# Slots of seven products done five and two in a two-block transformer kernel, with the fourth weight sum in place

## The chip, the cores and the metric

The kernel runs on one core of one Trainium2 chip. The metric is the time of one execution on the device in microseconds (us), the lower the better. All data is float32. Each time is that of one launch that computes everything from inputs in the chip's memory.

## What is computed

The reference is two small transformer blocks in a row on one sequence of 256 tokens with 1024 features. What the change touches are the four feed-forward (FFN) sublayers of the first block:

```python
def swiglu(h, w_gu, w_down):
    gate, up = jnp.split(h @ w_gu, 2, axis=-1)
    return (jax.nn.silu(gate) * up) @ w_down

for layer in range(2):
    x = sublayer(x, ..., lambda h: swiglu(h, ffn_w_gu[layer, 0], ffn_w_down[layer, 0]), 0.5)
    x = sublayer(x, ..., gla_mixer if layer == 0 else mla_mixer, 1.0)
    x = sublayer(x, ..., lambda h: swiglu(h, ffn_w_gu[layer, 1], ffn_w_down[layer, 1]), 0.5)
```

`w_gu` is 1024 x 5632, `w_down` 2816 x 1024. Shifts, scales and gates of every sublayer ("modulation") are `silu(c) @ cond_w[layer] + cond_b[layer]`, a vector times a large matrix. The second block has a convolution mixer, an attention, and two "peer" layers that gather rows of big tables by index; these gathers are the second half of the time.

## The kernel before

**Stages.** The first half is a list of stages, numbered 0 to 7: ffn, gla, ffn, kv, ffn, mla, ffn, conv. So the FFN stages are 0, 2, 4 and 6. Each engine (TensorE `pe`, DVE `dve`, ScalarE `act`, GpSimd `pool`, and `sp` for loads) has its own hand-written list of instructions, done strictly in order, with semaphores between engines. An engine that waits holds up all that is queued behind the wait.

**An FFN stage, gate part.** The gate and up weights come in 11 slots (0 to 10) of 2048 KB, through a ring of four buffers that `sp` fills; a buffer is free when TensorE has finished the slot's last product. A plain slot has two halves, `gate_up(s, 0)` and `gate_up(s, 1)`: 16 matmuls each with 128 x 128 weights and 256 tokens (a float32 matmul is two records in the trace). ScalarE makes the Silu of the gate half into `sg`, DVE multiplies it by the up half and stores the result in `actT`.

A slot listed in `SEVEN_SLOTS` is done instead in Strassen's manner (Winograd's form): the slot is a 2 x 2 block matrix with blocks a11, a12, a21, a22, the tokens are one with b11 to b22, and seven products of sums stand for eight. DVE makes the weight sums (`sum_slot`: s1 and s2 in `h`, a21 in place, s4 = a12 - s2 in the area `LAST_SUM`; each 128 x 1024) and, once a stage, four sums of the tokens (`sum_turned`). TensorE does products 1, 6, 5, 7 (`first_four`) between the two halves of the slot before it, and 3, 4, 2 (`last_three`) behind them. DVE adds three of them up after the first four (`sum_four`), and `mix` adds that sum to products 3 and 4 in PSUM and multiplies by the two Silus. In stage 4 only slots 2, 4 and 6 are of this kind; in the other three stages 2, 4, 6, 8 and 10 are.

**Order on DVE.** Beside this DVE does the modulation in "half steps": one half step is two passes of 128 x 1024 over 1024 KB of weights (L2185), and small additions. Weights come through three buffers by `pool`'s queue; load i waits until half step i - 3 is over. `BESIDE[n]` says which pieces (two half steps each) are done in stage n, `DOWN_HALVES[n]` at which steps of the down part one half step stands; the rest is spread by `halves(count)`, which does up to `count` of those left. The loop (L2380) for s = 1, 3, 5, 7, 9, where slot s + 1 is one of seven, is:

```python
gate_up(2 * s); halves(2)
sum_four(st, s + 1)
if s == 9: sum_weights(st, 0)
halves(2)
gate_up(2 * s + 1); acts(s); mix(st, s + 1)
if s < 9: acts(s + 1)
if s + 3 in SEVEN_SLOTS[st.n]: sum_slot(st, s + 3)
```

and behind the loop come `halves(2)`, `sum_weights(st, 1)`, `acts(10)`.

**Down part.** 11 steps p, again with seven products (five late ones put off): TensorE waits before step p for `sum_weights(p)` (four operations of 128 x 512) and `acts(p)` of DVE. From p = 2 on `sum_weights(p)` waits until TensorE has used the sums of p - 2, for there are two buffers, and for the down weights, whose ring buffers come free as the down part goes on. Steps 9 and 10 are both wanted before the products are finished one by one. TensorE enters the down part only when unit 19, the second half of slot 9, is stored (`have(st.u + 23)`).

**Rows.** Some modulation vectors are needed on all partitions: they are turned, written to memory (`write_row`) and read back by a spreading load (`spread_row`) on `pool`'s queue in the order of `ROWS`. The layer norm's gain and bias for stage 7 (`ln_g_2`, `ln_b_2`) are loaded by `pool` when the last seven-product slot's s4 has been read, because `LAST_SUM` lies in the same place.

Of the kernel before, what the change touches and what calls it, by code (L numbers as in the profile page):

```python
# [32 lines left out]
ALU = mybir.AluOpType  # L33
# [3 lines left out]
P = 128  # L37
# [48 lines left out]
SEVEN_SLOTS = {0: (2, 4, 6, 8, 10), 2: (2, 4, 6, 8, 10), 4: (2, 4, 6), 6: (2, 4, 6, 8, 10)}  # L86
SEVENS = [(n, s) for n in SEVEN_SLOTS for s in SEVEN_SLOTS[n]]
TURNED_SUMS = {0: 12544, 2: 7168, 4: 14 * T, 6: 6144}
LAST_SUM = {0: 6144, 2: 6144, 4: 13440, 6: 12560}
# [29 lines left out]
def pieces_of(n, lo, hi):  # L119
# [3 lines left out]
BESIDE = {0: pieces_of(0, 4, 6) + pieces_of(1, 0, 6) + pieces_of(2, 0, 3),  # L123
          1: pieces_of(2, 3, 4) + pieces_of(3, 0, 4) + pieces_of(2, 4, 6) + pieces_of(4, 0, 1),
          2: pieces_of(4, 1, 4) + pieces_of(5, 4, 6) + pieces_of(5, 0, 4) + pieces_of(8, 2, 4) + pieces_of(6, 0, 2),
          4: pieces_of(4, 4, 6) + pieces_of(6, 2, 4) + pieces_of(7, 0, 4) + pieces_of(9, 0, 4) + pieces_of(6, 4, 6),
          6: pieces_of(7, 4, 6) + pieces_of(8, 4, 6) + pieces_of(9, 4, 6) + pieces_of(8, 0, 2) + pieces_of(10, 0, 6)}
# [42 lines left out]
def _program(nc, ctx, a, out, stages):  # L170
# [164 lines left out]
    slot_sums_read = sem("slot_sums_read")  # L335
    last_sum_read = sem("last_sum_read")
    two_products = sem("two_products")
    first_copied = sem("first_copied")
    four_products = sem("four_products")
    four_summed = sem("four_summed")  # L340
# [178 lines left out]
    def slot_sum(st, m):  # L519

        if m < 2:
            return h_flat[:, m * 4 * T:(m + 1) * 4 * T].rearrange("p (k n) -> p k n", k=4)
        return view(LAST_SUM[st.n], 4, T)

    def turned_sum(st, m):

        return view(TURNED_SUMS[st.n] + m * 4 * P, 4, P)
# [225 lines left out]
    @block.gpsimd  # L753
    def _(pool):
        chain = Turn()

        def link(ins):
            ins.then_inc(pool_step, 1)
            pool.wait_ge(pool_step, chain.next())

        for i in range(2):
            modulation_weights(pool, i)

        link(pool.memset(ident[:], 0.0))
# [19 lines left out]
        for n, piece in enumerate(PIECES + [None] * 4):  # L784
            if piece:
# [10 lines left out]
        pool.wait_ge(last_sum_read, len(SEVENS))  # L796
        for j, name in enumerate(("ln_g_2", "ln_b_2")):
            pool.dma_start(ln[:, j, :], a[name][0, 0:1, :].to_broadcast([P, D])).then_inc(conv_ln_loaded, 16)
# [8 lines left out]
    def _(pe):  # L807
# [231 lines left out]
        def ffn(st):  # L1039
# [23 lines left out]
            def seven(s, product):  # L1063

                w = slot(st.w + s, KD, HALF)
                lhs, rhs = {1: (w[:, 0:4, 0:T], hT[:, 0:4, 0:P]), 2: (w[:, 4:8, 0:T], hT[:, 4:8, 0:P]),
                            3: (slot_sum(st, 2), hT[:, 4:8, P:]), 4: (w[:, 4:8, T:], turned_sum(st, 3)),
                            5: (slot_sum(st, 0), turned_sum(st, 0)), 6: (slot_sum(st, 1), turned_sum(st, 1)),
                            7: (w[:, 0:4, T:], turned_sum(st, 2))}[product]
                ps = seven_bank(st, s, product)  # L1070
                for c in range(2):
                    for k in range(4):
                        ins = pe.matmul(ps[:, c * P:(c + 1) * P], lhs[:, k, c * P:(c + 1) * P], rhs[:, k, :],  # L1073
                                        start=(product in (1, 5) and c == k == 0), stop=(k == 3), skip_group_check=True)
                return ins

            def first_four(s):
# [7 lines left out]
                pe.wait_ge(slot_summed, 3 * e + 1)  # L1085
# [5 lines left out]
            def last_three(s):  # L1091

                e = SEVENS.index((st.n, s))
                pe.wait_ge(four_summed, e + 1)
                pe.wait_ge(slot_summed, 3 * e + 3)
                seven(s, 3).then_inc(last_sum_read, 1)
                seven(s, 4).then_inc(unit_full, 1)
                seven(s, 2).then_inc(unit_full, 1)

            for s in range(1, 11):  # L1100
# [627 lines left out]
    def _(act):  # L1728
# [25 lines left out]
        def ffn(st):  # L1754
            for j in range(FT):
                first = (2, 5) if st.n else (4, 5)
                n = st.u + first[j] if j < 2 else st.u + 4 + j
                if j // 2 in SEVEN_SLOTS[st.n]:
                    if j % 2 == 0:
                        e = SEVENS.index((st.n, j // 2))  # L1760
                        act.wait_ge(slot_mixed, e + 1)
                        have(n - 1)
                        act.activation(sg[:, :, P:], by_unit(seven_bank(st, j // 2, 3)), ACT.Silu).then_inc(gate_ready, 1)
                        full(n + 1)
                        act.activation(sg[:, :, 0:P], by_unit(seven_bank(st, j // 2, 2)), ACT.Silu).then_inc(gate_ready, 1)
# [376 lines left out]
    def _(dve):  # L2142
# [204 lines left out]
        def ffn(st):  # L2347
# [32 lines left out]
            for s in range(1, 11):  # L2380
# [4 lines left out]
                if s + 1 in SEVEN_SLOTS[st.n]:  # L2385
                    sum_four(st, s + 1)
# [32 lines left out]
        def sum_turned(st):  # L2419
# [3 lines left out]
            t1, t2, t3, t4 = [turned_sum(st, m) for m in range(4)]  # L2423
            link(dve.tensor_tensor(t1, b12, b11, ALU.subtract))
            link(dve.tensor_tensor(t2, b22, t1, ALU.subtract))
            dve.tensor_tensor(t3, b22, b12, ALU.subtract)
            dve.tensor_tensor(t4, b21, t2, ALU.subtract).then_inc(turned_summed, 1)

        def sum_slot(st, s):
# [15 lines left out]
        def sum_four(st, s):  # L2445
# [8 lines left out]
            dve.tensor_tensor(sum_165, p7, sum_165, ALU.add).then_inc(four_summed, 1)  # L2454

        def mix(st, s):

            e = SEVENS.index((st.n, s))
            full(st.u + 4 + 2 * s)
# [20 lines left out]
        def sum_weights(st, p):  # L2480
# [7 lines left out]
            if p == 0:  # L2488
                dve.wait_ge(slot_summed, 3 * sum(n <= st.n for n, _ in SEVENS))
# [705 lines left out]
```

## Time and profile before

| | |
|---|---|
| median of 3 runs | 2720.69 us (2720.14 to 2722.89) |
| the profiled execution | 2719.31 us, span 2717.6 us |
| PE busy | 2407.9 us, 89% of the span |
| DVE busy | 1913.2 us, 70% |
| ACT busy | 627.1 us, 23% |
| POOL busy | 680.1 us, 25% |
| DMA | 931.73 MB, mean 343 GB/s |
| gather part, from about 1290 us | DMA share 0.99 |

Busy times are unions over the whole span, so they hide the order: an engine at 70% can still be the last one in a short stretch. A line of the view in order of time is: start, length, engine, line of the program, operation, output and inputs, shape, count, and in brackets the idle time before it with what ended it. Runs of equal instructions are put together in one line. The span is what the trace covers; the execution's own time is 1.7 us more.

### The profile page before, as it was taken

What the parts mean: (1) busy time and instruction counts of PE and PEld (TensorE: products, weight loads), DVE (VectorE), ACT (ScalarE), POOL (GpSimd) and SP (SyncE); (2) the same over time, 40 slices, a digit from 0 to 9 for tenths busy, and PEclk for the clock granted to TensorE, in tenths of its full rate; (3) what the DMA queues carried; (4) which work ended last, traced back from release to release, by engine and by line L of the source; (5) the groups of instructions that cost most, each with busy time, mean ns of one, the idle gap of its engine ahead of it and who ended that gap; (6) DMA issues with size and microseconds to landing.
All of it is one profiled execution on the core that took longest, in us unless ns stands there. A gap on an engine that the chain in (4) does not pass through costs nothing.

```text
span 2717.6 us, 28916 instructions
## 1 busy us (share of the span) xinstructions
PE 2407.9 (89%) x10595; PEld 1559.0 (57%) x10595; DVE 1913.2 (70%) x4094; ACT 627.1 (23%) x1796; POOL 680.1 (25%) x698
## 2 busy tenths in 40 slices
PE   7999999999999999999998878877978789877776
PEld 6974559947974689578544424634536445432222
DVE  5876647876767577835787876677887968864454
ACT  2001210001001210000233333433333433332222
POOL 1100100100100010100343444344444443443432
PEclk9999999999999999999999999988999899999999
DMA  9975926774885268775999999999999999999997
GB/s 382 361 283 202 369 104 269 304 275 174 345 326 215 101 246 343 307 286 198 375 421 421 421 421 419 422 404 418 421 404 419 421 417 420 417 396 421 421 421 324
DMA packets 120532, 931.73 MB, mean 343 GB/s; under 512 B 15133, under 2 KB 16565, under 8 KB 20422
## 3 DMA queue, kind: packets, MB, share of 16 engines
q0 software_dynamic: 94032, 670.65, 60.8%
q1 hardware_dynamic: 26358, 259.23, 23.7%
q8 instruction: 84, 1.38, 0.2%
q14 instruction: 58, 0.48, 0.0%
HBM read 928.74 MB, written 1.09 MB: 342 GB/s over the span
## 4 chain that ended last, share of the span: by engine, by line
PE 53%; DMA 27%; DVE 11%; issue 3%; ACT 3%; SPq 1%; POOL 1%; DVEq 0%; POOLq 0%
DMA ring<-in_peer_uv_dram,lamt 26%; PE psF L1455 11%; PE psR L1058 11%; PE psF L1073 8%; PE psF L963 4%; DVE ring L2888 3%; PE psR L963 3%; PE psR L900 2%; PE psR L930 2%; PE psR L889 2%; PE psR L1480 1%; POOL ring L747 1%; PE psF L1004 1%; PE psR L941 1%; ACT small L1910 1%
## 5 line engine op out<-in xcount | busy, mean ns | idle before, releaser
L1455 PE MATMUL psF<-ring,p_diag 128*128 128x512 f32 x1792 | 873.0, 632 | 241.8 <-ACT p_diag L1916 241.7
L2888 DVE SCALAR_TENSOR_TENSOR ring<-ring,h 128x1024 f32<-128x1024 f32 x512 | 620.8, 1224 | 343.3 <-DMA ring<-in_peer_uv_dram,lamt 340.2
L747 POOL DMA_INDIRECT ring<-in_peer_uv_dram,lamt x512 | 588.0, 1149 | 961.1 <-PE psF L1455 760.1
L1455 PEld LDWEIGHTS psF<-ring,p_diag 128*128 128x128 f32 x1792 | 338.8, 199 | 706.6 <-ACT p_diag L1916 366.0
L1058 PE MATMUL psR<-hT,ring 128*128 128x256 f32 x1408 | 310.1, 380 | 0.7 <-DMA ring<-in_gu_t_dram 0.7
L1058 PEld LDWEIGHTS psR<-hT,ring 128*128 128x128 f32 x1408 | 265.3, 191 | 34.8 <-DMA ring<-in_gu_t_dram 0.9
L1907 ACT ACTIVATE small<-small 128x2 f32<-128x2 f32 x255 | 51.8, 203 | 820.7 <-DVE ring L2888 820.5
L575 POOL DMA_DIRECT2D mring<-in_mod_t_dram x80 | 42.5, 532 | 755.6 <-DVE mring L2185 755.6
L1916 ACT ACTIVATE p_diag<-ident,small 128x128 f32<-128x128 f32 x446 | 158.2, 395 | 8.3
L1910 ACT ACTIVATE small<-small,gout 128x1 f32<-128x1 f32 x510 | 122.3, 287 | 8.4
L2185 DVE SCALAR_TENSOR_TENSOR mring<-mring,M 128x1024 f32<-128x1024 f32 x96 | 113.6, 1221 | 3.4 <-DMA mring<-in_mod_t_dram 3.4
L963 PE MATMUL psF<-ring,arena 128*128 128x512 f32 x248 | 113.6, 593 | 0.0
L1777 ACT ACTIVATE arena<-psR 128x256 f32<-128x256 f32 x50 | 19.2, 383 | 397.6 <-PE psR L1058 351.6
L2870 DVE SCALAR_TENSOR_TENSOR hT<-ring,small,hT 128x1024 f32<-128x1024 f32 x62 | 79.5, 1282 | 27.1 <-ACT small L1910 26.6
L1540 PEld LDWEIGHTS psR<-hT,mring 128*128 128x128 f32 x768 | 90.5, 194 | 10.3 <-issue 10.3
L575 POOL DMA_DIRECT2D M<-in_mod_t_dram x40 | 21.2, 530 | 290.0 <-DVE M L2185 260.1
L1540 PE MATMUL psR<-hT,mring 128*128 128x128 f32 x768 | 90.7, 277 | 0.0
L963 PEld LDWEIGHTS psF<-ring,arena 128*128 128x128 f32 x248 | 47.2, 190 | 59.2 <-issue 59.2
L1745 ACT ACTIVATE h<-psF 128x1024 f32<-128x1024 f32 x12 | 12.3, 1024 | 287.2 <-DVE psF L2515 233.2
L2185 DVE SCALAR_TENSOR_TENSOR mring<-mring,p_diag 128x1024 f32<-128x1024 f32 x64 | 75.7, 1221 | 0.0
L1073 PE MATMUL psF<-hT,ring 128*128 128x128 f32 x576 | 70.3, 276 | 0.2 <-DMA ring<-in_gu_t_dram 0.2
L1073 PE MATMUL psF<-arena,ring 128*128 128x128 f32 x576 | 70.2, 275 | 0.0
(402 smaller groups left out, 3282.9 us busy)
## 6 DMA issues: line engine op xcount, KB each, us to landing
ring<-in_gu_t_dram SPq DMA_DIRECT2D x44, 2048.0 KB, 10.9
mring<-in_mod_t_dram POOLq DMA_DIRECT2D x80, 1024.0 KB, 6.2
M<-in_mod_t_dram POOLq DMA_DIRECT2D x40, 1024.0 KB, 6.1
ring<-in_down_t_dram SPq DMA_DIRECT2D x20, 2048.0 KB, 10.3
mring<-in_tail_w_dram SPq DMA_DIRECT2D x40, 1024.0 KB, 9.5
ring<-in_conv_in_t_dram SPq DMA_DIRECT2D x12, 2048.0 KB, 9.3
ring<-in_gla_in_t_dram SPq DMA_DIRECT2D x6, 2048.0 KB, 9.7
ring<-in_out_t_dram SPq DMA_DIRECT2D x6, 2048.0 KB, 10.1
```

The source lines that it names most:

```text
L575: eng.dma_start(half_rows[i % HALVES].rearrange("p k n -> p (k n)"), w).then_inc(m_loaded[i % HALVES], 16)
L747: pool.indirect_dma_start(out=pair(n % PAIRS), out_offset=None, in_=rows, in_offset=bass.IndirectOffsetOnAxis(ap=s_idx[:, c:c + 1], axis=0 ...
L963: return pe.matmul(product_bank(st, m), lhs, rhs, start=(p == 0), stop=(p == PAIRED - 1))
L1058: ins = pe.matmul(ps[:, part * T:(part + 1) * T], w[:, k, part * 256 + c * P:part * 256 + (c + 1) * P], hT[:, k, :], start=(k == 0), stop= ...
L1073: ins = pe.matmul(ps[:, c * P:(c + 1) * P], lhs[:, k, c * P:(c + 1) * P], rhs[:, k, :], start=(product in (1, 5) and c == k == 0), stop=(k ...
L1455: ins = pe.matmul(psF[:, b, f * HALF:(f + 1) * HALF], p_diag[:, n % PAIRS, :], row_v(n % PAIRS)[:, f * HALF:(f + 1) * HALF], start=(i == 0 ...
L1540: ins = pe.matmul(ps[:, t * P:(t + 1) * P], w[:, k, t * P:(t + 1) * P], hT[:, k, b * P:(b + 1) * P], start=(k == 0), stop=(k == KD - 1))
L1910: act.activation(p_w[:, c + s:c + s + 1], p_gel[:, c + s:c + s + 1], ACT.Copy, scale=s_g[:, b, i + s:i + s + 1]).then_inc(w_ready, 1)
L1916: act.activation(p_diag[:, c + s, :], ident[:], ACT.Copy, scale=p_w[:, c + s:c + s + 1])\
L2185: ins = dve.scalar_tensor_tensor(w[:, t, :], w[:, t, :], 1.0, cond_row[st.n >= 7], ALU.mult, ALU.mult, accum_out=dst[:, t:t + 1])
L2870: ins = dve.scalar_tensor_tensor(sums, row, p_w[:, c:c + 1], sums, ALU.mult, ALU.add)
L2888: dve.scalar_tensor_tensor(row_u(c), row_u(c), 1.0, h[:, b, :], ALU.mult, ALU.mult, accum_out=p_dots[:, c:c + 1]).then_inc(dot_done, 1)
```

## The change

- `SEVEN_SLOTS[4]` has five slots as the others.
- Product 2 moves from the second to the first group: `first_five` is 1, 6, 5, 7, 2, and `last_two` is 3, 4. TensorE waits for ScalarE's copy of product 1 before product 2, which is put over it.
- s4 is no longer made in `sum_slot` but in `sum_five`, over a12 in the ring buffer, after the wait for the five products. `LAST_SUM` and the waits for its use are gone.
- `mix` waits for both products 3 and 4; the Silu of product 2 no longer comes last.
- The token sums of stage 4 lie in `M`, `brow`, `gout` and `lamt`; the third sum is made in two operations.
- Stage 0 has one piece (two half steps) more, stage 6 one fewer; `DOWN_HALVES[6]` is range(3, 9) and not range(2, 10). Some pieces are done in another order, and row (8, 1) comes after (7, 2).
- The `ln` loads stand on `pool`'s queue ahead of piece (7, 4), behind a wait for the output of stage 5.

```diff
-SEVEN_SLOTS = {0: (2, 4, 6, 8, 10), 2: (2, 4, 6, 8, 10), 4: (2, 4, 6), 6: (2, 4, 6, 8, 10)}
+SEVEN_SLOTS = {0: (2, 4, 6, 8, 10), 2: (2, 4, 6, 8, 10), 4: (2, 4, 6, 8, 10), 6: (2, 4, 6, 8, 10)}
...
-DOWN_HALVES = {0: range(3, 7), 2: range(3, 9), 4: range(3, 9), 6: range(2, 10)}
-ROWS = ((0, 2), (1, 2), (2, 2), (5, 2), (8, 1), (4, 2), (6, 2), (7, 2), (8, 0))
+DOWN_HALVES = {0: range(3, 7), 2: range(3, 9), 4: range(3, 9), 6: range(3, 9)}
+ROWS = ((0, 2), (1, 2), (2, 2), (5, 2), (4, 2), (6, 2), (7, 2), (8, 1), (8, 0))
...
+            if piece == (7, 4):
+                pool.wait_ge(x_ready, x_count(6))
+                for j, name in enumerate(("ln_g_2", "ln_b_2")):
+                    pool.dma_start(ln[:, j, :], ...)
...
                 seven(s, 6).then_inc(two_products, 1)
-                seven(s, 5).then_inc(slot_sums_read, 1)
-                pe.wait_ge(slot_summed, 3 * e + 2)
-                seven(s, 7).then_inc(four_products, 1)
+                seven(s, 5)
+                pe.wait_ge(slot_summed, 2 * e + 2)
+                seven(s, 7)
+                pe.wait_ge(first_copied, e + 1)
+                seven(s, 2).then_inc(five_products, 1)
...
-                pe.wait_ge(four_summed, e + 1)
-                pe.wait_ge(slot_summed, 3 * e + 3)
-                seven(s, 3).then_inc(last_sum_read, 1)
+                pe.wait_ge(five_summed, SEVENS.index((st.n, s)) + 1)
+                seven(s, 3).then_inc(unit_full, 1)
                 seven(s, 4).then_inc(unit_full, 1)
-                seven(s, 2).then_inc(unit_full, 1)
...
-            dve.wait_ge(slot_summed, 3 * e + 1)
-            dve.tensor_tensor(s4, a12, s2, ALU.subtract).then_inc(slot_summed, 1)
+            dve.wait_ge(slot_summed, 2 * e + 2)
...
             dve.wait_ge(first_copied, e + 1)
-            dve.wait_ge(four_products, e + 1)
+            dve.wait_ge(five_products, e + 1)
+            a12 = slot(st.w + s, KD, HALF)[:, 4:8, 0:T]
+            dve.tensor_tensor(a12, a12, slot_sum(st, 1), ALU.subtract)
```

## Rows read from the trace of the kernel before

**Rows 1.** Stretches: us, busy of PE, PEld, DVE, ACT, POOL; clock; DMA share; GB/s

```profile
416.80:548.30 131.50, 131.50 (x882) 123.37 (x881) 108.02 (x221) 9.59 (x25) 13.63 (x26) 1.00 0.79 308
...
548.30:614.50 66.20, 65.70 (x156) 29.10 (x155) 51.27 (x89) 4.52 (x8) 5.71 (x11) 1.00 0.67 259
...
664.80:798.80 134.00, 134.00 (x785) 122.65 (x784) 99.41 (x211) 8.81 (x23) 14.16 (x27) 1.00 0.84 329
...
798.80:865.70 66.90, 65.68 (x155) 29.05 (x154) 51.79 (x92) 4.52 (x8) 3.16 (x6) 1.00 0.57 216
...
963.00:975.00 12.00, 11.45 (x98) 11.02 (x97) 4.32 (x13) 3.00 (x6) 0.00 (x0) 1.00 0.03 14
...
1105.40:1178.30 72.90, 68.82 (x156) 30.02 (x155) 54.81 (x96) 3.08 (x5) 3.68 (x7) 0.95 0.69 275
...
1290.00:2717.00 1427.00, 1158.25 (x3991) 610.60 (x3989) 1033.16 (x2265) 480.99 (x1478) 586.95 (x511) 0.95 0.99 411
```

**Rows 2.** TensorE in order of time, slots 9 and 10 of stage 2

```profile
528.98 1.95 PE L1073 MATMUL psF<-hT,ring 128*128 128x128 f32 x16
...
536.13 7.07 PE L1058 MATMUL psR<-hT,ring 128*128 128x256 f32 x32
...
543.04 1.95 PE L1073 MATMUL psF<-hT,arena 128*128 128x128 f32 x16
...
548.39 1.88 PE L963 MATMUL psR<-h,arena 128*128 128x512 f32 x4
...
554.40 1.02 PE L963 MATMUL psR<-hT,arena 128*128 128x512 f32 x2
```

**Rows 3.** DVE in order of time, the same stretch

```profile
526.60 1.22 DVE L2441 TENSOR_TENSOR ring<-ring 128x1024 f32<-128x1024 f32 x1
...
527.74 1.22 DVE L2443 TENSOR_TENSOR arena<-ring,h 128x1024 f32<-128x1024 f32 x1
...
536.40 0.42 DVE L2452 TENSOR_TENSOR macc<-psF,macc 128x256 f32<-128x256 f32 x1 [0.94 <-PE psF L1073]
...
537.66 0.68 DVE L2492 TENSOR_TENSOR h<-ring 128x512 f32<-128x512 f32 x1
...
540.31 1.22 DVE L2185 SCALAR_TENSOR_TENSOR mring<-mring,p_diag 128x1024 f32<-128x1024 f32 x1
...
545.29 0.42 DVE L2363 TENSOR_TENSOR arena<-arena,psR 128x256 f32<-128x256 f32 x1
...
548.06 0.42 DVE L2467 TENSOR_TENSOR arena<-arena,macc 128x256 f32<-128x256 f32 x1 [0.55 <-ACT arena L1763]
...
549.35 0.68 DVE L2492 TENSOR_TENSOR hT<-ring 128x512 f32<-128x512 f32 x1
```

**Rows 4.** Waits late in down parts: timeline, critical chain, and one stretch

```profile
597.12 1.10 PE L963 MATMUL psR<-ring,arena 128*128 128x512 f32 x2 [0.50 <-DVE h L2495]
...
848.34 4.53 PE psR L963 x10
...
1129.24 0.69 DVE L2492 TENSOR_TENSOR hT<-ring 128x512 f32<-128x512 f32 x1 [3.55 <-DMA ring<-in_down_t_dram]
...
1157.89 0.14 issue
...
1157.20:1164.00 6.80, 5.97 (x7) 2.52 (x8) 1.85 (x3) 0.00 (x0) 0.00 (x0) 0.50 0.00 0
...
1158.03 2.05 PE L963 MATMUL psR<-ring,arena 128*128 128x512 f32 x2 [4.08 <-DVE h L2495]
...
1158.03 7.50 PE psR L963 x10
```

**Rows 5.** The gla stage: TensorE in order of time, and the critical chain

```profile
319.24 11.03 PE L941 MATMUL psR<-hT,ring 128*128 128x256 f32 x50 [2.15 <-DVE arena L2157]
...
304.87 10.38 DMA mring<-in_mod_t_dram
...
318.15 0.22 DVE small L2204
```

More of the change, by code:

```diff
@@ L84 @@
 ACT_SUMS = (7552, 10752, 10752, 8704)
-SEVEN_SLOTS = {0: (2, 4, 6, 8, 10), 2: (2, 4, 6, 8, 10), 4: (2, 4, 6), 6: (2, 4, 6, 8, 10)}
+SEVEN_SLOTS = {0: (2, 4, 6, 8, 10), 2: (2, 4, 6, 8, 10), 4: (2, 4, 6, 8, 10), 6: (2, 4, 6, 8, 10)}
 SEVENS = [(n, s) for n in SEVEN_SLOTS for s in SEVEN_SLOTS[n]]
-TURNED_SUMS = {0: 12544, 2: 7168, 4: 14 * T, 6: 6144}
-LAST_SUM = {0: 6144, 2: 6144, 4: 13440, 6: 12560}
+TURNED_SUMS = {0: 12544, 2: 7168, 6: 6144}
 SHARED_GROUPS = range(4, 36)
@@ L120, in pieces_of @@
     return [(n, j) for j in range(lo, hi)]
[L123 to L127, printed above, removed]
+BESIDE = {0: pieces_of(0, 4, 6) + pieces_of(1, 0, 6) + pieces_of(2, 0, 4),
+          1: pieces_of(3, 0, 4) + pieces_of(2, 4, 6) + pieces_of(4, 0, 2),
+          2: pieces_of(4, 2, 4) + pieces_of(5, 4, 6) + pieces_of(5, 0, 4) + pieces_of(6, 0, 4) + pieces_of(7, 0, 1),
+          4: pieces_of(4, 4, 6) + pieces_of(7, 1, 4) + pieces_of(9, 0, 6) + pieces_of(8, 4, 5) + pieces_of(6, 4, 6),
+          6: pieces_of(7, 4, 6) + pieces_of(8, 5, 6) + pieces_of(8, 2, 4) + pieces_of(8, 0, 2) + pieces_of(10, 0, 6)}
 PIECES = [piece for n in (0, 1, 2, 4, 6) for piece in BESIDE[n]]
-DOWN_HALVES = {0: range(3, 7), 2: range(3, 9), 4: range(3, 9), 6: range(2, 10)}
-ROWS = ((0, 2), (1, 2), (2, 2), (5, 2), (8, 1), (4, 2), (6, 2), (7, 2), (8, 0))
+DOWN_HALVES = {0: range(3, 7), 2: range(3, 9), 4: range(3, 9), 6: range(3, 9)}
+ROWS = ((0, 2), (1, 2), (2, 2), (5, 2), (4, 2), (6, 2), (7, 2), (8, 1), (8, 0))
 LATE = {(8, 2): (0, 0), (9, 2): (0, 1), (10, 0): (1, 0), (10, 1): (1, 1), (10, 2): (2, 0)}
@@ L334, in _program @@
     slot_summed = sem("slot_summed")
-    slot_sums_read = sem("slot_sums_read")
-    last_sum_read = sem("last_sum_read")
     two_products = sem("two_products")
     first_copied = sem("first_copied")
-    four_products = sem("four_products")
-    four_summed = sem("four_summed")
+    five_products = sem("five_products")
+    five_summed = sem("five_summed")
     slot_mixed = sem("slot_mixed")
@@ L519, in slot_sum, with turned_sum @@
     def slot_sum(st, m):
[L521 to L527, printed above, removed]
+        return h_flat[:, m * 4 * T:(m + 1) * 4 * T].rearrange("p (k n) -> p k n", k=4)
+    def turned_sum(st, m, k, count=1):
+        if st.n in TURNED_SUMS:
+            v = arena[:, TURNED_SUMS[st.n] + m * 4 * P:][:, 0:4 * P]
+        elif m == 2:
+            v = (gout if k < 2 else lamt)[:]
+            k %= 2
+        else:
+            v = M[:, 0, 1, m * 4 * P:(m + 1) * 4 * P] if m < 2 else brow[:].rearrange("p v n -> p (v n)")[:, 376:888]
+        tiles = v.rearrange("p (k t) -> p k t", t=P)
+        return tiles[:, k, :] if count == 1 else tiles[:, k:k + count, :]
     def seven_bank(st, s, product):
@@ L784, in _ @@
         for n, piece in enumerate(PIECES + [None] * 4):
+            if piece == (7, 4):
+                pool.wait_ge(x_ready, x_count(6))
+                for j, name in enumerate(("ln_g_2", "ln_b_2")):
+                    pool.dma_start(ln[:, j, :], a[name][0, 0:1, :].to_broadcast([P, D])).then_inc(conv_ln_loaded, 16)
             if piece:
@@ L795, in _ @@
                 written += 1
-        pool.wait_ge(last_sum_read, len(SEVENS))
-        for j, name in enumerate(("ln_g_2", "ln_b_2")):
-            pool.dma_start(ln[:, j, :], a[name][0, 0:1, :].to_broadcast([P, D])).then_inc(conv_ln_loaded, 16)
         for r in range(spread, len(ROWS)):
@@ L1065, in seven @@
                 w = slot(st.w + s, KD, HALF)
[L1066 to L1069, printed above, removed]
+                lhs = {1: w[:, 0:4, 0:T], 2: w[:, 4:8, 0:T], 3: w[:, 4:8, 0:T], 4: w[:, 4:8, T:], 5: slot_sum(st, 0),
+                       6: slot_sum(st, 1), 7: w[:, 0:4, T:]}[product]
                 ps = seven_bank(st, s, product)
@@ L1072, in seven, with first_five @@
                     for k in range(4):
-                        ins = pe.matmul(ps[:, c * P:(c + 1) * P], lhs[:, k, c * P:(c + 1) * P], rhs[:, k, :],
+                        rhs = hT[:, k, 0:P] if product == 1 else hT[:, 4 + k, 0:P] if product == 2 else \
+                            hT[:, 4 + k, P:] if product == 3 else turned_sum(st, {5: 0, 6: 1, 7: 2, 4: 3}[product], k)
+                        ins = pe.matmul(ps[:, c * P:(c + 1) * P], lhs[:, k, c * P:(c + 1) * P], rhs,
                                         start=(product in (1, 5) and c == k == 0), stop=(k == 3), skip_group_check=True)
                 return ins
-            def first_four(s):
+            def first_five(s):
                 e = SEVENS.index((st.n, s))
@@ L1105, in ffn @@
                 if s + 1 in SEVEN_SLOTS[st.n]:
-                    first_four(s + 1)
+                    first_five(s + 1)
                 gate_up(s, 1)
                 if s + 1 in SEVEN_SLOTS[st.n]:
-                    last_three(s + 1)
+                    last_two(s + 1)
             have(st.u + (23 if 10 in SEVEN_SLOTS[st.n] else 24))
@@ L1760, in ffn @@
                         e = SEVENS.index((st.n, j // 2))
+                        have(n - 1)
+                        act.activation(sg[:, :, 0:P], by_unit(seven_bank(st, j // 2, 2)), ACT.Silu).then_inc(gate_ready, 1)
                         act.wait_ge(slot_mixed, e + 1)
-                        have(n - 1)
                         act.activation(sg[:, :, P:], by_unit(seven_bank(st, j // 2, 3)), ACT.Silu).then_inc(gate_ready, 1)
-                        full(n + 1)
-                        act.activation(sg[:, :, 0:P], by_unit(seven_bank(st, j // 2, 2)), ACT.Silu).then_inc(gate_ready, 1)
                     continue
@@ L2385, in ffn @@
                 if s + 1 in SEVEN_SLOTS[st.n]:
-                    sum_four(st, s + 1)
+                    sum_five(st, s + 1)
                     if s == 9:
@@ L2422, in sum_turned @@
             b11, b12, b21, b22 = [hT[:, k:k + 4, b * P:(b + 1) * P] for k in (0, 4) for b in range(TB)]
-            t1, t2, t3, t4 = [turned_sum(st, m) for m in range(4)]
+            t1, t2, t4 = [turned_sum(st, m, 0, 4) for m in (0, 1, 3)]
             link(dve.tensor_tensor(t1, b12, b11, ALU.subtract))
             link(dve.tensor_tensor(t2, b22, t1, ALU.subtract))
-            dve.tensor_tensor(t3, b22, b12, ALU.subtract)
+            for k in (0, 2):
+                dve.tensor_tensor(turned_sum(st, 2, k, 2), b22[:, k:k + 2], b12[:, k:k + 2], ALU.subtract)
             dve.tensor_tensor(t4, b21, t2, ALU.subtract).then_inc(turned_summed, 1)
@@ L2433, in sum_slot @@
             w = slot(i, KD, HALF)
-            a11, a12, a21, a22 = w[:, 0:4, 0:T], w[:, 4:8, 0:T], w[:, 0:4, T:], w[:, 4:8, T:]
-            s1, s2, s4 = [slot_sum(st, m) for m in range(3)]
+            a11, a21, a22 = w[:, 0:4, 0:T], w[:, 0:4, T:], w[:, 4:8, T:]
+            s1, s2 = slot_sum(st, 0), slot_sum(st, 1)
             dve.wait_ge(w_loaded[home_of(i)], landed[i])
-            if s != SEVEN_SLOTS[st.n][0]:
-                dve.wait_ge(last_sum_read, e)
             link(dve.tensor_tensor(s1, a21, a22, ALU.add))
@@ L2441, in sum_slot, with sum_five @@
             dve.tensor_tensor(a21, a11, a21, ALU.subtract).then_inc(slot_summed, 1)
-            dve.wait_ge(slot_summed, 3 * e + 1)
-            dve.tensor_tensor(s4, a12, s2, ALU.subtract).then_inc(slot_summed, 1)
-        def sum_four(st, s):
+            dve.wait_ge(slot_summed, 2 * e + 2)
+        def sum_five(st, s):
             e = SEVENS.index((st.n, s))
@@ L2463, in mix @@
             dve.wait_ge(slot_mixed, e + 1)
-            dve.wait_ge(four_summed, e + 1)
-            for b, up in ((1, macc[:, 1, T:]), (0, seven_bank(st, s, 4))):
-                dve.wait_ge(gate_ready, t_gate.next())
+            dve.wait_ge(five_summed, e + 1)
+            dve.wait_ge(gate_ready, t_gate.next(2))
+            for b, up in ((0, seven_bank(st, s, 4)), (1, macc[:, 1, T:])):
                 dve.tensor_tensor(actT[:, 2 * s:2 * s + 2, b * P:(b + 1) * P], sg[:, :, b * P:(b + 1) * P],
@@ L2487, in sum_weights @@
                 dve.wait_ge(w_loaded[home_of(st.w + 11 + i)], landed[st.w + 11 + i])
-            if p == 0:
-                dve.wait_ge(slot_summed, 3 * sum(n <= st.n for n, _ in SEVENS))
             t2, t3, t4 = [weight_sums[p % 2][:, m, :] for m in range(3)]
```

9 lines of the change are left out of this document (4 added, 5 removed).

## The prediction

> **What bounds the kernel now.** I read the share of busy time by stretch first. In the second half (the peer gathers) the DMA engines are busy 0.99 of the time and move 411 GB/s, and nothing of the change lies there: that half keeps its 1427 us. In the feed-forward (FFN) stages TensorE is busy all the time: 131.50 of 131.50 us and 134.00 of 134.00 us while the gate and up products run, with DVE at 108.0 and 99.4 us and DMA at 0.79 and 0.84 [rows 1]. So the FFN stages end when TensorE ends, and every stall of TensorE there is time of the kernel. The rows of the down parts show where TensorE does stall: 66.2, 66.9 and 72.9 us for the same matmuls [rows 1]. The third view, TensorE and DVE in order of time around slot 9 and the start of the down part [rows 2, 3], is what I step through. A slot of two halves costs TensorE 2 x 6.91 = 13.82 us (one half is 536.13 to 543.04). Seven products cost 7.15 us (four of them, 528.98 to 536.13) plus 5.35 us (three, 543.04 to 548.39), 12.50 us [rows 2]. A slot of seven is worth 1.32 us, no more: twice as many columns in a matmul cost less than twice the time.
>
> **Stage 4, slots 8 and 10 as seven products.** 2 x 1.32 = 2.6 us less on TensorE, and the rows of whole gate parts agree: 134.0 with three such slots, 131.5 with five [rows 1]. This is on the path: -2.6.
>
> **Five and two, fourth sum in place.** The sums and products are the same in number: DVE loses one 1.22 us operation in `sum_slot` and gains it in `sum_five`. What moves is when. Let T be the start of product 1 of the slot (528.98 in the rows). Today four products are done at T+7.15, DVE starts at T+7.42. Now five are done at T+8.94, DVE starts at T+9.21, does the 1.22 us operation (the next starts 1.14 later, as 527.74 comes after 526.60) and the three additions (536.40 to 537.66, 1.26): ready at T+11.6. TensorE needs it after its half slot, at T+8.94+6.91 = T+15.85: hidden with 4.2 us to spare. Queued behind the new wait on DVE are two half steps (4.98 us, 540.31 to 545.29) and the `gate_up` product. They end at T+17.0, 1 us after TensorE has filled the unit; TensorE needs it only at T+19.4, so pairs at s = 1 to 7 stay covered. `mix` starts at T+19.6 in every version; its two products now come together and end 1.3 us later, and the shorter `sum_slot` gives 1.14 back. The copy of product 1, for which TensorE now waits before product 2, ends at T+4.2 by the order of the code, against T+7.15. The split third turned sum costs DVE about 0.15 us a stage, in a place with 4 us of room.
>
> **Slot 9, the last pair, in all four FFN stages.** Here `sum_weights(0)` stands in DVE's queue too (537.66 to 540.31, 2.65) [rows 3]. DVE's start of `gate_up(19)` is T + 9.21 + 1.14 + 1.26 + 2.65 + 4.98 = T+19.24, its end T+19.66, and a wake of TensorE takes 0.14 more (the step from DVE to TensorE at 1157.89) [rows 3, 4]. TensorE stands before the down part at T+19.41. A new stall of 0.4 us, in four stages (stage 0 too, which now has two half steps in that place): +1.6. Then `acts`, `mix` and the Silu behind it, 2.35 us (545.71 to 548.06), and two products of 0.42: DVE is free at T+22.8, today T+20.4 (549.35). `sum_weights(1)` follows (2.65 as above, 0.08 to its end): T+25.65 with the wake. TensorE wants it after seven down products of 0.86 us (548.39 to 554.40, 6.01), at T+25.8. Just covered in stages 0, 2 and 6.
>
> **The two half steps that are left over in stage 4.** It has 28 half steps, six of them in the down part, so 22 beside the gates. With three slots of seven all 22 found a place before the last `gate_up`. With five slots the loop takes 4 each at s = 1, 3, 5, 7, 9, which is 20, and the last two fall to the `halves(2)` behind the loop, in front of `sum_weights(1)`. So there DVE is at T+22.8+4.98 = T+27.8, and the weight sums reach TensorE at T+30.6, 4.8 us after it asks. The second of them works on data whose load can be issued only when slot 9's third half step is over (T+16.8). Such a load took 10.38 us in the slowest row that I have [rows 5]: T+27.2 against T+25.3 when it is wanted, so 0 to 1.9 late. I take 0.5, since loads of the ring run beside it. Stall 5.3 us (4.8 to 6.7): +5.3.
>
> **Does the clock fall behind that stall?** A stall of 4.08 us in stage 6 (TensorE starts again at 1158.03) was followed by 6.8 us at a granted clock of 0.50, the lower of the two levels, and the next ten matmul records took 7.50 us instead of 4.53: 3.0 us [rows 4]. A stall of 2.15 us was not followed by it: the 50 matmul records after it take 11.03 us, 0.22 each, as the 32 in 7.07 us [rows 2, 5]. 5.3 us is beyond the one that fell, so I take +3.0. The Trainium skill says the same by rule (TensorE: Matmul & The Clock Gate, "HAM oscillation"): a matmul stream with idle stretches in it is set back to half rate and pays for it again after each. By that page the fall is to be expected and rival B below should be rare; the trace has one stall of this size only.
>
> **Stage 6, two half steps fewer in the down part.** It goes from range(2, 10) to range(3, 9), which is what stage 2 has. Stage 6 now loses twice: its half step at p = 2 lets a modulation load go ahead of the down weights, and DVE waits 3.55 us for those (1129.24) [rows 4]; and a half step at p = 9 (2.5 us) stands directly in front of the last weight sums. TensorE waits 4.08 us and the clock falls. Stage 2, with the new order, waits 0.50 us and keeps its clock. The gain is the difference of the two down parts: 72.9 - 66.2 = 6.7 [rows 1]. Bounds: with stage 4's down part as the model 6.0. Stage 0 takes the pair that is moved, costed above.
>
> **The rest.** In the gla stage the waiting half steps are behind a load of modulation weights that lands at 315.25 (304.87 + 10.38); a transpose (0.22) and small additions that stand behind it now come a piece earlier: -0.4, an estimate [rows 5]. The two `ln` loads move from the end to the start of stage 6, on POOL's queue behind a wait for x of stage 5. Queued behind it are modulation loads 96 to 98 and the rows; together with the `ln` loads these are 4 MB, and between 963 and 975 the DMA engines are nearly empty (share 0.03) [rows 1], so 0. If that cover is gone DVE's first half steps of stage 6 are late, where DVE has some 3 us (T+6.1 to T+9.2) before it matters. Row (8, 1) now comes after (7, 2), long before its use: 0. Turned sums in other buffers: 0.
>
> **Sum.** -2.6 + 1.6 + 5.3 + 3.0 - 6.7 - 0.4 = +0.2 us, on the profiled execution's 2719.3 (span 2717.6 and 1.7 around it), 1.4 below the median of the runs. So 2720.69 + 0.2, say 2720.8.
>
> **The rivals.**
> A, the forecast: the 2.6 us and stage 6's 6.7 us are paid back by the stall in stage 4 and its clock. 2720.8, give or take 2.5 (bounds of the stall and of the 0.4s). Chance 0.48.
> B, no clock fall behind the stall of stage 4: 3.0 less, 2717.8. For it: one row only speaks for the fall. If the four small stalls are also nothing, 2716.2. Chance 0.30.
> C, slower. In slot 9's second pair the half steps wait for their data. Stage 0 has none there today, and all four stages now come to `sum_weights(1)` with only 0.15 us in hand, so any lateness goes to TensorE in each of them. It decides when a load issued at T+3.6 takes over 10.6 us; the worst seen was 10.38 [rows 5]. At 2 us late in four stages: +8, 2728.8. Against it: in stage 2 the same half steps start at 540.31 without a wait [rows 3]. Chance 0.11.
> D, the leftover half steps cost nothing, because they find DVE idle earlier than I reckon (DVE would have to be some 5 us ahead): 2720.8 - 5.3 - 3.0 = 2712.5. Chance 0.08.
> E, the change doesn't do what it says (slots 8 and 10 save nothing, since DVE, now at 108 of 131.5 us in such a stage, holds TensorE up in every pair): 2720.8 + 2.6 + five times 1 us = 2728.4. Chance 0.03.
>
> **Numbers.** A measurement tells 0.2%, 5.4 us, from no change: 2715.3 to 2726.1. A lies within it, B nearly all, C and E outside, D outside on the fast side. Faster 0.11, within 0.79, slower 0.10. Range for 8 in 10: 2714.5 to 2725.0.
>
> **What would show it.** In the new profile: 12.50 us for seven products, as seven x 1.79; gate part of stage 4 at 131.5; DVE idle before the in-place sum until the fifth product; TensorE idle of 0.4 us before each down part; one idle of about 5 us at the second step of stage 4's down part, with granted clock 0.50 behind it; stage 6's down part at 66.2 and its wait for down weights gone. The prediction is wrong if the last wait of stage 6 stays (then some +6), or if DVE idles in stage 4 in front of the leftover half steps.

## The result

| | before | changed |
|---|---|---|
| median of 20 runs each | 2720.93 us (2718.17 to 2725.25) | 2727.60 us (2724.53 to 2729.67) |
| ratio, 95% interval | | 1.0021 (1.0015 to 1.0027) |
| the profiled execution's span | 2717.6 us | 2727.0 us |

The change makes the kernel slower, by 5.7 us (4.1 to 7.3) by the ratio. I had forecast no difference, 2720.8 with a range from 2714.5 to 2725.0.

The head of the profile page of the changed kernel: TensorE is busy 7.5 us less than before (2407.9 to 2400.4) and the span is 9.4 us longer. So TensorE idles more.

```profile
span 2727.0 us, 29074 instructions
...
PE 2400.4 (88%) x10691; PEld 1558.8 (57%) x10691; DVE 1924.3 (71%) x4114; ACT 627.9 (23%) x1798; POOL 684.2 (25%) x698
```

The view by stretches of the changed kernel, with the columns of [rows 1]: the gate part of stage 4, its down part, and the down part of stage 6.

```profile
668.70:800.60 131.90, 131.82 (x882) 123.36 (x881) 104.43 (x208) 9.22 (x24) 12.81 (x25) 1.00 0.79 299
800.60:878.20 77.60, 67.73 (x152) 29.60 (x153) 58.80 (x108) 4.90 (x9) 2.92 (x6) 0.93 0.53 207
1118.40:1184.50 66.10, 65.52 (x152) 28.90 (x153) 51.93 (x92) 3.46 (x6) 1.90 (x4) 1.00 0.65 256
```

Against [rows 1] the gate part has fallen from 134.0 to 131.9, the down part of stage 6 from 72.9 to 66.1, and the down part of stage 4 has grown from 66.9 to 77.6. In that one TensorE is busy for 67.7 us only and its mean clock is 0.93. TensorE and DVE in order of time show why; the first five lines are TensorE's, the next three DVE's, the last is POOL's issue of the load that DVE waits for.

```profile
780.94 1.95 PE L1077 MATMUL psF<-hT,ring 128*128 128x128 f32 x16
...
800.64 1.98 PE L967 MATMUL psR<-h,arena 128*128 128x512 f32 x4
...
804.18 2.74 PE L967 MATMUL psF<-ring,arena 128*128 128x512 f32 x6
815.53 3.75 PE L967 MATMUL psR<-hT,arena 128*128 128x512 f32 x4 [8.61 <-DVE hT L2495]
819.08 1.26 PE L967 MATMUL psF<-hT,arena 128*128 128x512 f32 x2
...
803.60 1.22 DVE L2187 SCALAR_TENSOR_TENSOR mring<-mring,p_diag 128x1024 f32<-128x1024 f32 x1
...
810.14 1.23 DVE L2187 SCALAR_TENSOR_TENSOR M<-M,p_diag 128x1024 f32<-128x1024 f32 x1 [3.98 <-DMA M<-in_mod_t_dram]
...
812.64 0.69 DVE L2492 TENSOR_TENSOR hT<-ring 128x512 f32<-128x512 f32 x1
...
797.86 0.53 POOL L578 DMA_DIRECT2D M<-in_mod_t_dram  x1 [10.17 <-DVE M L2187]
```

The slot of seven begins at T = 780.94. DVE gets to the first leftover half step at T+22.7 (803.60); the second waits 3.98 us for its weights, whose load took 12.3 us from issue (797.86 to 810.14); the weight sums (L2492) come behind both, and TensorE stands idle for 8.61 us. Then four records take 3.75 us; four of the same shape took 1.98 at 800.64. The granted clock behind the idle is at the lower of its two levels for 4.1 us:

```profile
815.50:819.60 4.10, 4.07 (x5) 1.83 (x6) 3.46 (x8) 0.00 (x0) 0.00 (x0) 0.51 0.65 270
```

Stage by stage, from TensorE's first record of each part, changed less before: stage 0 +1.18 (1.08 of it up to the down part), stage 2 +0.39, stage 4's gate part -2.33, its down part +10.95, stage 6's gate part +0.29, its down part -6.64. The sum is +3.8. Two stretches differ from run to run in either kernel, the gla stage and the gathers; they are the subject of two of the runs below.

### The profile page after: what moved, and what is told of

The parts are those of the page before. It is cut to its first block and busy times, and to the rows that moved or that the text cites. A ratio compares the mean times of both kernels' runs of the same rounds, so it can differ in the third digit from the quotient of the medians.

```text
span 2727.0 us, 29074 instructions
## 1 busy us (share of the span) xinstructions
PE 2400.4 (88%) x10691; PEld 1558.8 (57%) x10691; DVE 1924.3 (71%) x4114; ACT 627.9 (23%) x1798; POOL 684.2 (25%) x698
## 5 line engine op out<-in xcount | busy, mean ns | idle before, releaser
L1062 PE MATMUL psR<-hT,ring 128*128 128x256 f32 x1280 | 282.9, 379 | 0.0
L1062 PEld LDWEIGHTS psR<-hT,ring 128*128 128x128 f32 x1280 | 240.2, 190 | 31.0
L1077 PE MATMUL psF<-hT,ring 128*128 128x128 f32 x960 | 116.9, 275 | 0.0
L1077 PEld LDWEIGHTS psF<-hT,ring 128*128 128x128 f32 x960 | 115.1, 192 | 2.1
L1748 ACT ACTIVATE h<-psF 128x1024 f32<-128x1024 f32 x12 | 12.3, 1024 | 285.4 <-DVE psF L2515 231.4
```

Source lines behind the costliest of these rows:

```text
L1062: ins = pe.matmul(ps[:, part * T:(part + 1) * T], w[:, k, part * 256 + c * P:part * 256 + (c + 1) * P], hT[:, k, :], start=(k == 0), stop= ...
```

## The experiments

Each edit is against the changed kernel unless it says otherwise.

### Is it the leftover half steps?

```diff
-DOWN_HALVES = {0: range(3, 7), 2: range(3, 9), 4: range(3, 9), 6: range(3, 9)}
+DOWN_HALVES = {0: range(3, 7), 2: range(3, 9), 4: range(1, 9), 6: range(3, 9)}
...
             acts(10)
+            if 1 in DOWN_HALVES[st.n]:
+                half_step()
```

> The changed kernel with stage 4's two leftover half steps put into its down part: one behind acts(10), one behind the third weight sum (DOWN_HALVES[4] = range(1, 9)). Nothing is left out. Theory 1 (leftover): the 8.6 us idle of TensorE at the second down step of stage 4 and the clock fall behind it (2 to 3 us) come from these two half steps alone, standing in front of sum_weights(1) and waiting 3.98 us for data. Then stage 4's down part falls from 78.1 to about 67 us and the kernel is 10 to 11 us faster than the changed one, near 2717, some 4 us below the kernel before. Rival (five slots crowd DVE): DVE has 22 half steps and five slots of seven in that stage wherever they stand; the idle moves to later steps of the same down part and the down part stays above 74 us, the kernel above 2723.

Measured 2717.51 us against 2721.17 for the kernel before, measured beside it, ratio 0.9988 (0.9979 to 0.9998). Stage 4's gate and down part, by stretches:

```profile
666.30:798.20 131.90, 131.84 (x883) 123.38 (x881) 104.43 (x208) 9.23 (x24) 12.79 (x25) 1.00 0.77 298
798.20:867.50 69.30, 66.03 (x152) 28.65 (x153) 58.41 (x109) 4.90 (x9) 2.94 (x6) 1.00 0.58 233
```

The long idle and the clock fall are gone with two half steps put in another place, nothing else being changed. The rival has a share: the down part is at 69.3, not 67, because with eight half steps in it DVE comes late at its end. TensorE in order of time:

```profile
841.92 1.96 PE L967 MATMUL psR<-h,arena 128*128 128x512 f32 x4 [0.47 <-DVE h L2497]
...
847.63 1.10 PE L967 MATMUL psR<-ring,arena 128*128 128x512 f32 x2 [1.18 <-DVE hT L2497]
850.29 1.10 PE L967 MATMUL psR<-ring,arena 128*128 128x512 f32 x2 [1.56 <-DVE h L2497]
```

Before the change this part has one such wait:

```profile
848.34 1.10 PE L963 MATMUL psR<-ring,arena 128*128 128x512 f32 x2 [1.22 <-DVE h L2495]
```

The three waits, 3.21 us, are 2.0 more than that one, of the 2.6 us by which the down part is longer than before; from start to start of the records a wait costs some 0.25 us more than the idle time in brackets, which is most of the rest. What five slots give in the gate part (2.3) the two half steps that lose their place take back.

### Three slots in stage 4, the rest of the change kept

```diff
-SEVEN_SLOTS = {0: (2, 4, 6, 8, 10), 2: (2, 4, 6, 8, 10), 4: (2, 4, 6, 8, 10), 6: (2, 4, 6, 8, 10)}
+SEVEN_SLOTS = {0: (2, 4, 6, 8, 10), 2: (2, 4, 6, 8, 10), 4: (2, 4, 6), 6: (2, 4, 6, 8, 10)}
```

> The changed kernel with three slots of seven in stage 4, as before the change; the rest of the change stays. Nothing is left out. Theory 1 (leftover): all 22 half steps find a place ahead of the last gate product, so the stall goes and two slots cost 2.6 us more: stage 4's gate part 134.2, down part 66.9, the kernel 8.5 us faster than the changed one, 2719. Rival (the five-and-two order itself costs the time): stages 0 and 2 are 0.3 us slower as in the changed kernel and stage 4 keeps a stall of over 3 us before or in its down part; the kernel above 2723.

Measured 2714.95 us, ratio to before 0.9983 (0.9973 to 0.9993).

```profile
665.90:800.10 134.20, 134.20 (x786) 122.66 (x786) 98.58 (x208) 8.81 (x23) 14.15 (x27) 1.00 0.84 328
800.10:866.80 66.70, 65.48 (x153) 28.82 (x153) 51.78 (x92) 4.52 (x8) 1.58 (x3) 1.00 0.45 171
```

Stage 4 is as before the change, and the kernel 4 us faster than I expected from theory 1 (the changed kernel's median less 8.5 is 2719). In stage 4 the traces account for 8.6 us of the difference to the changed kernel (2.33 given back, 10.95 gained). The medians differ by 12.7, the two ratios to the kernel before by 10.3; what lies beyond 8.6 isn't explained by stage 4. The five-and-two order by itself is cheap: gate parts of stages 2 and 6 are 0.3 us longer than before, and stage 0 gets to its down part at 181.7. Before the change it was 180.5, and in the next version, which has the extra piece in stage 0 but the old order, 180.8.

### The moved piece alone, in the kernel before

Against the kernel before:

```diff
-BESIDE = {0: ... + pieces_of(2, 0, 3),
+BESIDE = {0: ... + pieces_of(2, 0, 4),
...
-DOWN_HALVES = {0: range(3, 7), 2: range(3, 9), 4: range(3, 9), 6: range(2, 10)}
+DOWN_HALVES = {0: range(3, 7), 2: range(3, 9), 4: range(3, 9), 6: range(3, 9)}
```

The pieces of the stages between shift along by one.

> The kernel before with only one piece (two half steps) moved from stage 6 to stage 0 and the down half steps of stage 6 at range(3, 9); slots and products as before. Nothing is left out. Expected from the traces of both: stage 6's down part falls from 73.2 to 66.5 us. The gla stage (from the end of stage 0 to the start of stage 2) took 170.0 us before and 172.5 in the changed kernel. Theory 1 (the piece): it is the other order of pieces there that makes the modulation loads come 0.8 us later and lets the clock fall, so it takes 172 to 173 here too and the kernel is 4 us faster than before, 2716.5. Rival (chance or the five-and-two order): it takes 170 here and the kernel is 6.5 us faster than before, 2714.

Measured 2713.12 us, ratio 0.9974 (0.9964 to 0.9984). Stage 6's down part took 66.40 us against 73.17, stage 4 is as before, and the gla stage took 170.5: the rival's number. The same kernel in another measurement:

> The kernel before with one piece moved from stage 6 to stage 0, once more, with more rounds: is it really the fastest of all? In the first measurement it was 2713.1 us against 2717.4 for the version with five slots in every stage and nothing left over, while their traces differ by 0.1 us up to the first gather once a clock fall in stage 5 (1.7 us) is set apart. If the fronts tell the truth, it comes to 2715 here, 5.6 us below the kernel before; if the first measurement does, to 2713, 8 us below.

2715.42 us against 2721.59, ratio 0.9978 (0.9969 to 0.9987), 6 us faster than the kernel before. The fronts told the truth: the first gather is issued 5.6 and 5.9 us earlier. Stage 6's down part in this run:

```profile
1106.30:1172.30 66.00, 65.51 (x155) 28.89 (x154) 50.13 (x86) 3.08 (x5) 2.62 (x5) 1.00 0.67 264
```

So the part of the change that pays is this one, and it needs none of the rest. It is the fastest version that I ran, with the three-slot version beside it within the error.

### Why was the load late?

```diff
+                    halves(2)
                     if s == 9:
                         sum_weights(st, 0)
-                    halves(2)
```

> The changed kernel with one edit at slot 9 in all four FFN stages: the second pair of half steps stands ahead of sum_weights(0), not behind it. Nothing is left out and DVE's total is the same. Theory 1a (the load of the second leftover half step is late because it is issued together with two ring loads of 2048 KB): it is issued 2.7 us earlier, ahead of the first of them, and lands at least 2.7 us earlier, so DVE's idle of 3.98 us in front of it in stage 4 falls below 1.3 and TensorE's stall from 8.6 to 5 or 6 us; the clock falls still. The kernel 3 us faster than the changed one, 2724.5. Rival 1b (such a load takes what it takes, by the rate of the queue that all modulation loads share): DVE's idle stays at 3.5 to 4 us, TensorE's stall at 8.6, and the time is as the changed kernel's.

Measured 2723.10 us, ratio to before 1.0011 (1.0001 to 1.0021). TensorE and DVE of this kernel in order of time (T = 777.9), and POOL's issue of the load in question:

```profile
808.41 3.75 PE L967 MATMUL psR<-hT,arena 128*128 128x512 f32 x4 [4.55 <-DVE hT L2495]
...
803.03 1.23 DVE L2187 SCALAR_TENSOR_TENSOR M<-M,p_diag 128x1024 f32<-128x1024 f32 x1
...
792.15 0.53 POOL L578 DMA_DIRECT2D M<-in_mod_t_dram  x1 [7.52 <-DVE M L2187]
```

The wait for the load is gone, all 3.98 us of it, and the idle of TensorE is 4.55 us: the two half steps by themselves. The ring loads are issued at 796.98 and 800.55 in the changed kernel, at 793.93 and 797.50 in this one:

```profile
796.98 3.90 SPq L638 DMA_DIRECT2D ring<-in_down_t_dram  x2
...
793.93 3.90 SPq L638 DMA_DIRECT2D ring<-in_down_t_dram  x2
```

The DMA view of the two kernels tells the difference; first the changed kernel from 797 to 812, then this one from 792 to 803.5 (kind of queue: packets, MB, share of the 16 engines; then issues with the us to landing):

```profile
q1 hardware_dynamic: 279, 4.19, 69.3%
q0 software_dynamic: 206, 1.56, 24.5%
...
M<-in_mod_t_dram POOLq DMA_DIRECT2D x1, 1024.0 KB, 12.2
```

```profile
q1 hardware_dynamic: 125, 2.05, 44.6%
q0 software_dynamic: 227, 1.73, 39.3%
...
M<-in_mod_t_dram POOLq DMA_DIRECT2D x1, 1024.0 KB, 5.0
```

Issued between two ring loads of 2048 KB, 0.9 us behind the first, the 1024 KB of modulation weights take 12.2 us, and the queue that they share with the next modulation loads has a quarter of the engines. Issued 2.7 us earlier in the slot, 1.8 us ahead of the first ring load, they take 5.0 and have landed (797.14) when the second is issued. The next modulation load comes 2.5 us behind in both kernels, so it isn't what differs. That is theory 1a, more strongly than I had put it; 1b is out.

### Does the stall cost clock?

The version above, with 18 matmuls added that nobody reads, into an unused bank:

```diff
             for p in range(PAIRED - 2):
+                if st.n == 4 and p == 1:
+                    for _ in range(18):
+                        pe.matmul(psW[(st.u + 22) % 3][:, 0:P], ident[:], ident[:], start=True, stop=True)
                 sums_ready(p)
```

> The version with the half steps first (stall of 4.7 us, then granted clock 0.50 for 6.8 us; stage 4's down part 74.25 us), with 18 matmuls of 128 columns added on TensorE into an unused PSUM bank ahead of the second down step of stage 4, some 4 us of work that nobody reads. Nothing is left out. Theory 2 (the fall of the clock behind the stall costs 2 to 3 us and comes from the idle time): the granted clock stays at 1.00 there and the down part is 2.0 to 2.5 us shorter, 72. Rival (the matmuls behind the stall are slow for another reason, or the added ones cost as much as they save): 74 or more.

Measured 2717.13 us, ratio to before 0.9982 (0.9973 to 0.9991). By stretches, first the version without the added matmuls (down part, and the stretch behind the stall), then with them:

```profile
797.50:871.40 73.90, 68.04 (x152) 29.67 (x153) 58.76 (x109) 4.90 (x9) 2.64 (x5) 0.95 0.54 212
806.10:812.90 6.80, 4.49 (x6) 1.93 (x7) 5.67 (x12) 0.00 (x0) 0.13 (x1) 0.50 0.99 423
```

```profile
798.30:869.90 71.60, 69.76 (x188) 33.00 (x189) 58.63 (x109) 4.91 (x9) 2.64 (x5) 1.00 0.55 218
806.90:813.70 6.80, 6.27 (x27) 3.71 (x27) 6.59 (x14) 0.00 (x0) 0.14 (x1) 1.00 0.99 423
```

```profile
804.50 4.18 PE L976 MATMUL psR<-ident 128*128 128x128 f32 x36
...
809.22 1.95 PE L967 MATMUL psR<-hT,arena 128*128 128x512 f32 x4 [0.53 <-DVE hT L2498]
```

The clock stays at its upper level and the part is 2.3 us shorter, with the stall of the kernel's own matmuls as it was: 4.55 us, now filled up to the last 0.53. The Trainium skill has the fall as a rule (TensorE: Matmul & The Clock Gate, "HAM oscillation"), and here the trace agrees: granted clock 0.50 behind the idle of 4.55 us, 1.00 behind the same time filled.

The timed runs of the two versions differ by more: 7.9 us by their ratios to the kernel before, in two measurements, give or take nearly 4. The trace can't show this. The profiled execution without the added matmuls was the fastest of its ten (2719.98 us, median 2723.10), the one with them the slowest of its ten (2719.21). I hold only the 2.3 us to be shown.

### Second profiles

> The changed kernel as it is, a second look. Two stretches of its first profile are in question. The gla stage took 172.5 us in it and 169.5 to 170.0 in three other kernels whose program is the same up to there (before: 170.0): if this is chance of the loads, this look shows 170 and TensorE's stall in front of L945 is 0.3 to 1 us, not 3.0; if it belongs to the change, 172.5 again. The second leftover half step of stage 4 waited 3.98 us for a load of 12.3 us: if that belongs to the place of its issue (beside two ring loads) it is 3.5 to 4.5 us again; if by chance, under 2.

The changed kernel again, 2727.21 us. The late load belongs to the place:

```profile
807.92 1.23 DVE L2187 SCALAR_TENSOR_TENSOR M<-M,p_diag 128x1024 f32<-128x1024 f32 x1 [3.96 <-DMA M<-in_mod_t_dram]
```

3.96 us where the first profile had 3.98. The gla stage took 170.6 this time, not 172.5. But TensorE's stall in it, which I had expected at 0.3 to 1 us, is there again:

```profile
319.03 4.30 PE L945 MATMUL psR<-hT,ring 128*128 128x256 f32 x11 [2.77 <-DVE arena L2159]
```

So such a stall goes with 170.6 us as with 172.5. In the four other versions with the same pieces up to there it was 0.20 to 1.01 us, at 169.5 to 170.4 us for the stage, and in the kernel before 2.15.

> The kernel before as it is, a second look. In its first profile the stretch from the first to the last gather took 1400.9 us, in the two of the changed kernel 1403.9 and 1404.5. If that is chance, this look may lie anywhere from 1400 to 1405; if the change has a price in the gathers, it is 1401 again. The down part of stage 6 should show the idle of 4.1 us again, and the gla stage 169.5 to 172.5.

The kernel before again, one run of 2726.34 us. The down part of stage 6 shows its idle of 4.08 us again. The gla stage took 175.3 us, longer than in any other trace:

```profile
246.70:422.00 175.30, 165.73 (x626) 97.87 (x625) 98.49 (x200) 34.79 (x70) 10.45 (x20) 0.96 0.59 227
```

So this stage lies between 169.5 and 175.3 us by chance of the loads and of the clock, in the old kernel as in the new, and nothing shows that any of the 2.5 us by which the first two profiles differ there belongs to the change. From the first to the last gather it took 1402.7 us, where the first profile had 1400.9 and the changed kernel 1403.9 and 1404.5. The other versions took from 1400.3 to 1405.1, so this too can be chance; a price of 1 or 2 us there is neither shown nor excluded.

### A place for everything

One more piece moved from stage 4 to stage 0, so that no half step is left over:

```diff
-BESIDE = {0: ... + pieces_of(2, 0, 4),
+BESIDE = {0: ... + pieces_of(2, 0, 5),
...
-DOWN_HALVES = {0: range(3, 7), 2: range(3, 9), 4: range(3, 9), 6: range(3, 9)}
+DOWN_HALVES = {0: range(3, 9), 2: range(3, 9), 4: range(3, 9), 6: range(3, 9)}
```

> The changed kernel with one piece (two half steps) of stage 4 moved to stage 0, so that stages 0 and 4 both have 26 half steps, 20 beside the gates and 6 in the down part (DOWN_HALVES[0] = range(3, 9)); the pieces between shift along. Nothing is left out. By theory 1 nothing is left over in stage 4: its gate part 131.8, its down part 66.9, stage 0's down part as stage 2's (up to 0.5 us longer). The front 7 to 7.5 us shorter than before, the kernel near 2713.5, about as fast as the version with the piece moved alone or 1 to 2 us faster. Rival (crowding): stage 4's down part stays above 69 us as in the version with eight half steps in it (69.7), and the kernel is at 2716 or above.

Measured 2717.37 us, ratio to before 0.9982 (0.9973 to 0.9991).

```profile
667.70:799.60 131.90, 131.84 (x883) 123.38 (x881) 104.43 (x208) 9.22 (x24) 12.81 (x25) 1.00 0.77 298
799.60:866.40 66.80, 65.51 (x152) 28.90 (x153) 53.73 (x99) 4.91 (x9) 1.88 (x4) 1.00 0.54 210
```

Stage 4 has both now, 131.9 and 66.8, as theory 1 says, and crowding is out. But it is no faster than the moved piece alone. What five slots in stage 4 gain (2.3) goes to the small stalls, against the version with the moved piece alone: 1.3 by the end of stage 0's gate part, 0.6 in its down part, 0.3 to 0.7 in front of each other down part. The time expected from theory 1, 2713.5, wasn't reached: 2717.37 is the rival's number (2716 or above), though its reason, a long down part in stage 4, is not there. The trace also has a fall of the clock in stage 5, worth 1.7 us, but one trace can't tell how much of a median that is. The intervals of this version and of the moved piece (0.9978) overlap.

## Why the prediction was wrong

The steps, in the order of the prediction:

- **TensorE bounds the FFN stages, and the gathers are not touched.** Right.
- **1.32 us for each slot of seven.** Right: -2.3 measured on the gate part of stage 4, which is -2.6 and the 0.3 of the next point.
- **0.4 us in front of each down part.** Right in kind and near in size for three stages: 0.28 in stages 2, 4 and 6. In stage 0 it is 0.64, and TensorE arrives 0.4 us later besides (0.1 to 0.5 in the five other profiles with the same pieces in stage 0 and this order), which I didn't follow up. +1.9 in all, forecast +1.6.
- **`sum_weights(1)` just in time in stages 0, 2 and 6.** Right: no idle at the second down step there.
- **The leftover half steps of stage 4.** The mechanism was right, and so was its first term: DVE at T+22.8 forecast, T+22.7 measured, and with the load in time the stall is 4.55 to 4.7 us, forecast 4.8. The step that failed is the term behind it, the load of the second half step. I took 0.5 us and bounded it by 1.9, with the slowest modulation load that I had picked out (10.38 us) as the bound [rows 5]. It is 3.98 us, by a load of 12.3 us. That row was of the gla stage; the question was what a load takes beside two ring loads of 2048 KB that are issued within 3 us of it. I named these loads in one clause and gave them 0.5 us. This is 3.5 us, most of the miss, and DVE's idle in front of the leftover half steps is the sign of being wrong that the prediction names last.
- **The clock falls behind that stall.** Right, at 2.2 to 2.3 us where I took 3.0. The clock was already down when TensorE started again, and less of the slow stretch was left for matmuls: 4.1 us from 815.5 on, against 6.0 in stage 6 before (1158.0 to 1164.0).
- **Stage 6 gains 6.7.** Right: 6.6. The moved `ln` loads and row (8, 1), put at 0, cost nothing that shows: its gate part is longer by the 0.3 in front of the down part only.
- **gla 0.4 less.** Not to be seen in a stage that scatters by 5 us.

The trace of the kernel before had the answer on the late load. 10.38 us was not its slowest modulation load: of the 117 issued between 60 and 1180 us, 19 took longer. One was issued at the same place of stage 2, T+16.5, between two ring loads (543.23 and 548.59). POOL's issue, the two of the ring, and the DMA view from 545 to 561:

```profile
545.47 0.53 POOL L575 DMA_DIRECT2D M<-in_mod_t_dram  x1 [1.97 <-DVE M L2185]
...
543.23 5.68 SPq L635 DMA_DIRECT2D ring<-in_down_t_dram  x2
...
M<-in_mod_t_dram POOLq DMA_DIRECT2D x1, 1024.0 KB, 15.1
```

It took 15.1 us and cost nothing there, since its half step comes only in the down part. From T+16.8 such a load lands at T+31.9, 6.6 us after T+25.3, and the 3.98 us measured would have lain within the bounds. Rival C takes the same 10.38 us for the worst seen.

With the measured terms, -2.6 + 1.9 + 8.7 + 2.2 - 6.6, my sum gives +3.6, and the trace of the parts +3.8. The timed ratio says +5.7 with 4.1 as its lower end. Some 2 us are left that I can't place: the two stretches that scatter, gla and the gathers, are long enough to hide that much, and two profiles of each kernel don't settle it.

Of the rivals, B (no fall of the clock) and D (the leftover half steps are free) are refuted by the traces. B got 0.30 because one stall only spoke for the fall; the gather part of the same trace had more, such as an idle of 6.23 us up to 1446.04 with a granted clock of 0.51 from 1443.8 to 1450.6. C had the right direction and a kindred mechanism, a half step that waits for its data. But I put it at slot 9's second pair in all four stages, where no wait showed, and not at the leftover pair, where I had the issue time in hand (T+16.8) and the ring loads beside it. E is refuted: the slots save what they should. That the kernel might be slower had 0.10 in my numbers, although C and E, both outside on that side, had 0.14 between them; the four stalls and the leftover pair all pull one way, and only stage 6 the other, so a late load of a few us more was enough.

## What to carry to other kernels

Before you give an engine more to do in one stretch, count what was already waiting for a place there: two slots of seven saved 2.3 us of matmuls and drove two background steps onto the one spot where the next stage's operands were being made, for 11 us. When a step is moved to a new place, its data moves too: look at when its load can be issued now and what else is in the queues at that time, and search the trace for a load at that place and for the longest of all, not for one slow load elsewhere. And try each part alone: the piece moved from stage 6, with its new places in the down part, was worth 6 us by itself, and the rest of the change took it back and more.

## What the runs showed of the hardware

- A 1024 KB load issued between two 2048 KB loads of another queue took 12.2 us, with 24.5% of the DMA engines' time on its own queue; issued 2.7 us earlier, ahead of both, it took 5.0. Both profiles of the changed kernel gave the same wait to 0.02 us.
- Filling an idle of 4.55 us on TensorE with matmuls that nobody reads kept the granted clock at 1.00 and gave back 2.3 us.
- One unchanged stage took from 169.5 to 175.3 us in the traces of these runs; they differ there in the time at which loads landed and in falls of the clock.
